# Eight blocks of a hybrid decoder layer on one core: the handover between blocks, the places of the stages, and the split of the V sums between TensorE and VectorE

### What does this kernel compute?

```python
def decoder_layer(x, p, wkv_prev, shift_prev, lp):
    proj = rmsnorm(x, norm_mix_g) @ w_in
    ya, wkv_new, shift_new = rwkv_group(proj[..., :P_A], ...)   # recurrent attention, 8 heads of 64
    yc, v_rows = chunk_mlp(proj[..., P_A:], ...)
    x = x + jnp.concatenate([ya, yc], axis=-1) @ w_out
    x = x + peer_ffn(rmsnorm(x, norm_ffn_g), peer_wq, peer_subkeys, peer_u, peer_v)
    gate = jax.nn.sigmoid(rmsnorm(x, norm_ple_g) @ ple_gate_w)
    return x + (p @ ple_w) * gate, wkv_new, shift_new, v_rows

def peer_ffn(h, wq, subkeys, U, V):
    q = (xt @ wq).reshape(T, PEER_HEADS, 2, D_HALF)
    sc = jnp.einsum('thcd,cnd->thcn', q, subkeys)
    sv, si = lax.top_k(sc, PEER_TOPK)
    ...                                   # the best 16 of the sums of pairs give eidx and gate
    u_rows = jnp.take(U, e_b, axis=0)
    act = gelu(jnp.einsum('tkd,td->tk', u_rows, x_b)) * g_b
    v_rows = jnp.take(V, e_b, axis=0)
    return jnp.einsum('tk,tkd->td', act, v_rows)
```

### What was edited?

`handoff` for the next block is now called at the end of an iteration, ahead of `finish`, and waits there for the last U product. PE_SHARE gives TensorE 61 of a block's 128 V sums (before, 74): of units 22 to 25 one of four instead of two, of units 26 and 27 one instead of four, of unit 31 one instead of four; VectorE gets 67 instead of 54. SPREAD and many stage weights are new, which moves the stages against the expert steps. The score product of a query group is issued behind the first piece of the next group's weights instead of behind its last, and ScalarE evacuates the scores ahead of the next query. In the attention halves, the masking of MrbT and MrkT on VectorE and the product TX on TensorE in levels 1 and 3 get a stage of their own, "keep". In the tail, TensorE and ScalarE turn the embedding rows one stage earlier, and ScalarE copies the embedding products two stages later.

```diff
--- before.py
+++ after.py
@@ -55,10 +55,10 @@
 NU, NV = 8, 8
 UNIT = 4
 UNITS = HK // UNIT
-SPREAD = 123
+SPREAD = 125
 SHIFT_COLS = [slice(c, min(c + 512, PA)) for c in range(0, PA, 512)]
 
-PE_SHARE = {0: 2, 3: 1, 9: 3, 13: 2, 26: 4}
+PE_SHARE = {0: 2, 3: 1, 9: 3, 13: 2, 22: 1, 28: 4, 31: 1}
 MOST_PE = max(PE_SHARE.values())
 RMS_EPS, LN_EPS, GN_EPS = 1e-6, 1e-5, 64e-5
 NEG = -3.0e38
@@ -90,7 +90,7 @@
 NORM = lambda name: [f"{name}_{part}" for part in ("mean", "var", "root", "scale")]
 HALF_STAGES = lambda g: (
     [f"h{g}_{part}" for part in ("turn", "products", "TT", "TI")]
-    + [f"h{g}_{part}{m}" for m in range(1, LEVELS) for part in ("merge", "update")]
+    + [f"h{g}_{part}{m}" for m in range(1, LEVELS) for part in (("merge", "keep", "update") if m in (1, 3) else ("merge", "update"))]
     + [f"h{g}_{part}" for part in ("solve", "SR0", "dS0", "SR1", "dS1", "Y")]
 )
 FRONT_STAGES = (
@@ -155,12 +155,12 @@
 
 
 STAGE_WEIGHTS = {
-    "t_sum": 33, "t_norm": 25, "t_turn": 15, "t_xT": 13, "gate2": 10, "gate": 94, "y_norm": 10, "y": 14, "norm": 12, "norm2": 12,
+    "t_sum": 60, "t_norm": 40, "t_turn": 50, "t_xT": 13, "gate2": 10, "gate": 94, "y_norm": 10, "y": 14, "norm": 12, "norm2": 34,
     "turn": 15, "xT": 14, "win5": 55, "win": 108, "ln_mean": 26, "ln_var": 20, "ln_root": 5, "ln_scale": 30, "shift": 19, "lora": 55,
     "lora_add": 22, "kk": 34, "gmlp": 36, "key": 26, "bonus": 38, "kk_norm": 30, "cum": 18, "hats": 26, "masked_v": 28,
-    "h_turn": 42, "h_products": 32, "h_TT": 38, "h_TI": 42, "h_merge": 48, "h_update": 18, "h_update5": 8, "h_solve": 28,
-    "h_SR": 14, "h_dS": 14, "h_Y": 14, "gn_mean": 20, "gn_var": 16, "gn_root": 5, "gn_scale": 24, "gn_bonus": 18, "gn_gate": 20,
-    "wout2": 8, "wout": 98, "xn2": 16, "x2T": 18, "q": 45, "top": 14, "topb": 14, "ctop": 18, "soft": 10,
+    "h_turn": 42, "h_products": 32, "h_TT": 38, "h_TI": 42, "h_merge1": 30, "h_merge3": 30, "h_keep": 18, "h_merge": 48, "h_update": 18, "h_update5": 8, "h_solve": 28,
+    "h_SR": 14, "h_dS": 14, "h_Y": 14, "gn_mean": 4, "gn_var": 14, "gn_root": 2, "gn_scale": 6, "gn_bonus": 4, "gn_gate": 18,
+    "wout2": 8, "wout0": 175, "wout1": 130, "xn2": 16, "x2T": 30, "q0": 150, "q1": 60, "q": 45, "top": 14, "topb": 14, "ctop": 18, "soft": 10,
     "digita": 14, "digitb": 14, "digitc": 14, "expert": 14, "Ltop": 8, "Ltopb": 8, "Lctop": 10, "Lsoft": 8,
     "Ldigita": 8, "Ldigitb": 8, "Ldigitc": 8, "Lexpert": 8,
 }
@@ -422,7 +422,6 @@
         def drive(front, tail, late, expert, finish, handoff, peer_sample, eng):
 
             def iteration(i, has_tail, has_peer):
-                handoff(i)
                 names = stages_of(i, has_tail, has_peer)
                 run = play(by_turns(*([tail(i)] if has_tail else []), *([late(i - 1)] if has_peer else []), front(i)), names)
                 before = [sum(stage_weight(name) for name in names[:k]) for k in range(len(names))]
@@ -437,6 +436,7 @@
                 for _ in run:
                     done += 1
                 assert done == total
+                handoff(i + 1)
                 if has_peer:
                     finish(i)
             iteration(0, False, False)
@@ -444,7 +444,6 @@
             for i in range(2, NB):
                 iteration(i, True, True)
             iteration(NB, True, True)
-            handoff(NB + 1)
             run = play(tail(NB + 1), TAIL_STAGES)
             for name in TAIL_STAGES:
 
@@ -907,10 +906,10 @@
                                 last.then_inc(used, 1)
                             if piece == 0 and g:
                                 release(i, f"wq{g - 1}", f"q{g - 1}")
+                                keys(i, g - 1, n)
                         filled(i, f"q{g}", last)
                     else:
                         release(i, f"wq{g - 1}", f"q{g - 1}")
-                    if g:
                         keys(i, g - 1, n)
                 if not prompt:
 
@@ -965,6 +964,8 @@
                     heads4(i, f"X{g}{m}", lambda b, h, hh: mm(hd(b, h), hd(MT[g], h), hd(TIg, h), start=True, stop=True), g)
                     after_read(pe, i, f"X{g}{m}")
                     heads4(i, f"TXt{g}{m}", lambda b, h, hh: mm(hd(b, h), hd(XXg, h), hd(TTg, h), start=True, stop=True), g)
+                    if m in (1, 3):
+                        yield f"h{g}_keep{m}"
                     if m < LEVELS - 1:
                         heads4(i, f"TX{g}{m}", lambda b, h, hh: mm(hd(b, h), hd(TTg, h), hd(XXg, h), start=True, stop=True), g)
                 yield f"h{g}_solve"
@@ -1009,12 +1010,13 @@
                 j = i - 2
                 n = NS if isinstance(i, int) and j == NB else P
 
-                yield "t_norm"
+                yield "t_sum"
                 pe.wait_ge(sig("p_loaded"), 16 * j + 16)
                 b = take(pe, i, "t_pT")
                 settle(pe)
                 turn(b[:, 0:n], ptile[0:n, 0:P])
                 filled(i, "t_pT", turn(b[:, P:P + n], ptile[0:n, P:2 * P]))
+                yield "t_norm"
                 after_read(pe, i, "t_pT")
                 w = [wpiece(pe, i, "ple", k) for k in range(2)]
                 for c in range(2):
@@ -1207,11 +1209,11 @@
                     has_read(i, f"x2T{k}", fn(xT[:, 4 * k:4 * k + 4, 0:n], b[:, 0:4 * n].rearrange("p (k t) -> p k t", k=4), ACT.Copy))
                 for g in range(PAIRS + 1):
                     yield f"q{g}"
+                    if g:
+                        evac(i, f"sc{g - 1}", sc_all[0:n, (g - 1) * 512:g * 512], 512, n)
                     if g < PAIRS:
                         b = see(act, i, f"q{g}")
                         has_read(i, f"q{g}", fn(query(g)[:, :, 0:n], b[:, :].rearrange("p (c t) -> p c t", c=4)[:, :, 0:n], ACT.Copy))
-                    if g:
-                        evac(i, f"sc{g - 1}", sc_all[0:n, (g - 1) * 512:g * 512], 512, n)
                 yield "soft"
                 soft(i, n, 0)
                 if not prompt:
@@ -1246,16 +1248,18 @@
             def tail(i):
                 j = i - 2
                 n = NS if isinstance(i, int) and j == NB else P
+                yield "t_sum"
+                b = see(act, i, "t_pT")
+                has_read(i, "t_pT", fn(loraT[:, 0:2, 0:n], b[:, 0:2 * P].rearrange("p (k t) -> p k t", k=2)[:, :, 0:n], ACT.Copy))
                 yield "t_norm"
                 act.wait_ge(sig("x2_ready"), j + 1)
                 rms_root("n3", n, 6)
-                b = see(act, i, "t_pT")
-                has_read(i, "t_pT", fn(loraT[:, 0:2, 0:n], b[:, 0:2 * P].rearrange("p (k t) -> p k t", k=2)[:, :, 0:n], ACT.Copy))
-                evac(i, "ple0", uv[0:n, 0:512], 512, n)
-                evac(i, "ple1", uv[0:n, 512:1024], 512, n)
                 yield "t_turn"
                 act.wait_ge(sig("n3_rs"), j + 1)
                 fn(z[0:n, :], x[0:n, :], ACT.Copy, scale=st[0:n, 8:9]).then_inc(sig("t_xn_ready"), 1)
+                yield "t_xT"
+                evac(i, "ple0", uv[0:n, 0:512], 512, n)
+                evac(i, "ple1", uv[0:n, 512:1024], 512, n)
                 for c in range(2):
                     yield f"gate{c}"
                     evac(i, f"gate{c}", xn_gate(c)[0:n, :], WC, n, ACT.Sigmoid)
@@ -1629,11 +1633,9 @@
                 has_read(i, f"M{g}", put(TIg, m_pairT[:, :], b[:, :]))
                 keep("MakT")
                 for m in range(1, LEVELS):
-                    yield f"h{g}_merge{m}"
-                    if m == 1:
-                        keep("MrbT")
-                    if m == 3:
-                        keep("MrkT")
+                    if m in (1, 3):
+                        yield f"h{g}_keep{m}"
+                        keep("MrbT" if m == 1 else "MrkT")
                     yield f"h{g}_update{m}"
                     if m < LEVELS - 1:
                         b = see(ve, i, f"TX{g}{m}")
@@ -1670,6 +1672,7 @@
             def handoff(i):
 
                 if not isinstance(i, int) or 0 < i <= NB:
+                    wait_pos(ve, sig("u_used"), (i - 1) * HK)
                     v.tensor_copy(pgate[:, 0:HK // 2], gate[:, 0:HK // 2])
                     v.tensor_copy(px[:, :], xn2[:, :]).then_inc(sig("handed"), 1)
                     ve.wait_ge(sig("handed"), i)
```

### What does the profiler show before the change?

One profiled execution on the slowest core, in us unless ns is written; L12 is line 12 of the kernel. 1 busy time (PEld: TensorE's weight loads), 2 busy tenths in 40 slices (PEclk: granted clock), 3 DMA queues, 4 the chain that ended last, 5 costly groups with the idle time before them and its releaser, 6 DMA issues. The chain is left out here.

```text
span 4013.9 us, 39400 instructions
## 1 busy us (share of the span) xinstructions
PE 3003.8 (75%) x11794; PEld 1696.7 (42%) x11794; DVE 2943.2 (73%) x6405; ACT 867.0 (22%) x1753; POOL 2167.1 (54%) x2142
## 2 busy tenths in 40 slices
PE   6757788778777787778776887778777888753775
PEld 3743455235542455336532455236533555211431
DVE  1458886788569886788579876888579876888582
ACT  1111311322122312321121212231122211220112
POOL 1016665567446764567456654567456654465440
PEclk9878899889999899989999899989999899976688
DMA  5069999999999999999999999999999999998975
GB/s 165 18 226 387 363 371 381 390 390 386 349 341 415 375 379 386 377 388 364 368 368 416 366 374 359 381 396 369 356 371 416 357 376 363 370 356 299 360 278 196
DMA packets 453858, 1399.44 MB, mean 349 GB/s; under 512 B 44129, under 2 KB 55681, under 8 KB 453650
## 3 DMA queue, kind: packets, MB, share of 16 engines
q0 software_dynamic: 297216, 1082.26, 69.6%
q1 hardware_dynamic: 156434, 314.66, 21.2%
HBM read 1386.84 MB, written 9.93 MB: 348 GB/s over the span
## 5 line engine op out<-in xcount | busy, mean ns | idle before, releaser
L704 POOL DMA_INDIRECT uring<-in_peer_u_dram,eidx x1024 | 1059.8, 1035 | 1073.6 <-DVE ph L1749 539.7
L1047 PE MATMUL peer_acc<-vring,dg 128*128 128x512 f32 x2368 | 1230.5, 665 | 334.0 <-ACT dg L1095 318.0
L716 POOL DMA_INDIRECT vring<-in_peer_v_dram,eidx x1024 | 1071.5, 1046 | 673.1 <-PE peer_acc L1047 370.4
L1749 DVE CUSTOM_DVE_ANT_0 uring<-uring,peer_x 128x1024 f32<-128x1024 f32 x1024 | 1232.8, 1215 | 57.0 <-DMA uring<-in_peer_u_dram,eidx 33.0
L1047 PEld LDWEIGHTS peer_acc<-vring,dg 128*128 128x128 f32 x2368 | 477.4, 213 | 934.7 <-issue 531.6
L799 PE MATMUL bank<-wbuf,xT 128*128 128x512 f32 (+3 forms) x1440 | 662.8, 604 | 188.9 <-DMA wbuf<-in_w_in_dram 127.5
L1742 DVE SCALAR_TENSOR_TENSOR accv<-vring,pact,accv 128x1024 f32<-128x1024 f32 x424 | 545.4, 1286 | 47.1 <-issue 44.1
L799 PEld LDWEIGHTS bank<-wbuf,xT 128*128 128x128 f32 (+1 forms) x1440 | 256.2, 186 | 580.1 <-issue 277.1
L904 PE MATMUL bank<-xT,wbuf 128*128 128x128 f32 (+1 forms) x2304 | 291.2, 283 | 64.4 <-DMA wbuf<-in_peer_wq_dram 61.7
L904 PEld LDWEIGHTS bank<-xT,wbuf 128*128 128x128 f32 x2304 | 282.7, 202 | 89.2 <-DMA wbuf<-in_peer_wq_dram 74.4
L1095 ACT ACTIVATE dg<-ident,pact 128x128 f32<-128x128 f32 x592 | 200.5, 392 | 488.0 <-DVE pact L1730 474.4
(11 more groups left out here) (295 smaller groups left out, 3168.7 us busy)
## 6 DMA issues: line engine op xcount, KB each, us to landing
wbuf<-in_w_in_dram SPq DMA_DIRECT2D x198, 512.0 KB, 11.8
wbuf<-in_peer_wq_dram SPq DMA_DIRECT2D x144, 512.0 KB, 9.0
wbuf<-in_w_out_dram SPq DMA_DIRECT2D x72, 512.0 KB, 8.4
wbuf<-in_ple_gate_w_dram SPq DMA_DIRECT2D x72, 512.0 KB, 6.8
uring<-in_peer_u_dram,eidx POOLq DMA_INDIRECT x1024, 7.1
vring<-in_peer_v_dram,eidx POOLq DMA_INDIRECT x1024, 7.1
wbuf<-in_ple_w_dram SPq DMA_DIRECT2D x18, 512.0 KB, 11.4
ms<-in_shift_mu_dram SPq DMA_DIRECT2D x9, 896.0 KB, 11.5
```

Source lines behind the costliest of these rows:

```text
L704: gp.indirect_dma_start(uring[:, s, :], None, peer_u, expert_rows(n, j)).then_inc(sig(f"u{s}_full"), 16)
L716: gp.indirect_dma_start(vring[:, s, :], None, peer_v, expert_rows(n, j)).then_inc(sig(f"v{s}_full"), 16)
L1047: last = mm(acc[c][:, :], dg[:, n % 2, at, :], vring[:, s, c * 512:(c + 1) * 512], start=(n + at == 0), stop=(n == UNITS - 1 and j == pe_e ...
L1749: v.tensor_tensor_reduce(out=uring[:, s, :], in0=uring[:, s, :], in1=px[:, :], scale=1.0, scalar=0.0, op0=ALU.mult, op1=ALU.add, accum_out ...
```

### How fast was the old version?

| what | value |
|---|---|
| median of 3 runs | 4017.14 us (4015.83 to 4039.15) |
| the profiled execution | 4015.68 us, span 4013.9 us |
| PE busy | 3003.8 us (75%) |
| DVE busy | 2943.2 us (73%) |
| ACT busy | 867.0 us (22%) |
| POOL busy | 2167.1 us (54%) |
| moved by DMA | 1399.44 MB, mean 349 GB/s |
| granted TensorE clock, mean | 0.892 |
| copy of the block's input at the handover (DVE, line 1674), 8 times | first at 280.0 us, last at 3400.6 us |

### What was predicted before the run?

The fixed order, with VectorE waiting while U rows lie ready, was taken to set the pace, no engine being full. Half of 38.2 us of waits (19) less 6 gives 13 us an iteration, about 104 over eight: 3913 us, between 3830 and 4015.

### Did it help?

Run time went down by 1.2%.

The changed kernel takes 3973.16 us (median of three, 3967.8 to 3979.46), against 4017.14 us before. The ratio is 0.9878, with a 95% interval of 0.9841 to 0.9914: it is 1.2% faster. An iteration, from one copy of the block's input to the next, takes (3373.9 - 278.3) / 7 = 442.2 us; before it was 445.8 us. Seven iterations give 25 us of the 42.6 us by which the span fell; 16 us more lie behind the last copy, in the last iteration and the tails.

A forecast was written before the change was run, and what follows sets the result against it.

The forecast's parts named there:

- 13 us in each of eight iterations: Whole kernel: 19 us recovered less 6 us for added V sums, about 104 us over eight iterations.
- the likeliest case: Whole kernel: faster by over 1%, chance 0.74; within 1% had 0.17 and slower 0.09.
- the price: VectorE: 13 more V sums, 16.7 us an iteration, a third landing where VectorE is full, counted as 6 us.
- 38.2 us of VectorE's waits: Waits in an iteration for scores 15.3, output projection 9.2, TensorE's sum 6.81 and turned tail input 6.94 us.
- The recovered half: Of 38.2 us of waits, half was taken as lost to fuller DMA and new waits, leaving 19 us.
- VectorE's slack from 1977 to 2017 us: Units 22 to 27, with ten of 13 added V sums: VectorE is slack, busy 21.1 of 40 us.
- the four waits: VectorE's waits for first scores, output projection, TensorE's sum and turned tail input at the handover, together 38.2 us an iteration.
- a tenth as free: DMA engines: 347 to 379 GB/s now against 416 reached in two 40 us stretches, so about a tenth is spare.
- the way to the slower side: DMA really limits at 0.97 and new weights crowd the busy first half: 8 us lost an iteration, 4080 us; slower 0.09.
- TensorE's relief: Moved V sums take 19 us off TensorE, which has 101 busy of 120 us ahead and feeds projection and scores.

### Why was the prediction right in direction and wrong in size?

The prediction was 3913 us, 104 us below the kernel before, as 13 us in each of eight iterations; measured were 44 us less. Its range, 3830 to 4015 us, held the time, and faster was the likeliest case.

**The main cause.** The new weights take expert steps away from the attention's end, and the rows that are not fetched there have to be fetched elsewhere, where for 240 of 442 us the DMA engines run at their best rate of about 417 GB/s already. Counted as DMA time lost against that rate, the change fills 19.3 us of holes in an iteration, at the handover, at the output projection and scores, and at the choice of experts. It opens 14.5 us of new ones, 10.0 of them between the recurrent attention's last small products and the start of the output projection. In that stretch of VectorE's program five U products lie in 35.1 us instead of eight in 32.7, and the DMA rate is 283 GB/s instead of 341. With the weights of the gn stages (the attention's group norm and gate) and of the output projection's two stages put back and all the rest of the change kept, seven lie there, the stretch moves 381 GB/s, and the kernel takes 3896.31 us, 3.1% below the kernel before instead of 1.2%.

**The step that missed: the price.** The prediction summed 38.2 us of VectorE's waits, took half as recovered (19 us), and set 6 us against it, a third of the V sums that VectorE gets. The price of 6 us is the term that failed. In DMA time it was 14.5 us, and it was of another kind; 4.8 us are left of the 19.3, where the prediction kept 13, and the iteration became 3.6 us shorter. The V sums cost nothing that shows: with them put back on TensorE the kernel took 3996.25 us, 0.7% below the kernel before, so it was no faster than the changed one. The price was the expert steps. A block has 128 of them; each that fills a wait at the output projection or the scores has to be taken from another stage. The prediction counted the places that got steps and not the places that gave them, though the diff shows them: the gn weights fall from 103 to 48 in sum, and those of the output projection's two stages rise from 196 to 305. Between the attention's small products and the output projection the schedule has six steps where it had nine.

**The recovered half: a number met by luck.** 19.3 us of DMA time came back, and the prediction had 19. But it reckoned in waits of VectorE, of which 31.5 of 38.2 us went, and its half already allowed for new waits. Part of the 19.3 us (2.1) lies at the choice of experts, which was not among its waits. It had also read VectorE's slack from 1977 to 2017 us, while the U products of the units with ten of the thirteen moved V sums run at 1898 to 2003 us; VectorE was slack there as well, busy 76 of the 120 us up to 2017.

**Waits are not time.** Two of the four waits left the list and the others shrank, 31.5 us an iteration in all, and the iteration became 3.6 us shorter. The wait for the output projection shows it best: over seven iterations it fell from 74.1 to 36.3 us with the change, and with the gn and output projection weights put back it was 69.5 us again, in the kernel that is faster than both.

**How far the DMA engines really are the limit.** The prediction took a tenth as free and named the ceiling as the way to the slower side. Both hold in part. The changed kernel runs at 415 to 418 GB/s for some 240 of 442 us, where nothing can be won without moving less. With half of each V row gathered, the kernel before took 3939.67 us and the changed one 3825.22, so the change was worth 114.5 us instead of 44. So part of its gain is hidden by the load of the transfers. The ceiling is not the only limit: the lighter transfers would save 80 us an iteration at 417 GB/s, an estimate from 34 MB less, and saved 19.2. The Trainium skill's HBM Reference (section "Specifications (TRN2)") gives about 425 GB/s for a core that streams alone, bounded by its 16 DMA engines; the traces agree, whose slices of 20 us, in every kernel, stay at or below 421 GB/s.

**TensorE's relief.** The prediction took 19 us off TensorE ahead of the projection. TensorE's busy time did fall (3003.8 to 2899.4 us), and the clock granted to it fell too, from 0.892 to 0.867 of full speed: its projection products took 640 instead of 604 ns on the mean. With the V sums put back on TensorE and the rest kept the clock was 0.881 to 0.887. In the new hole it was 0.79, before 0.91, and that does not come from the V sums, as it was 0.78 there with them put back. The clock does not make the hole by itself: with both groups of weights back, one iteration had 0.65 in that stretch, seven U products and still 344 GB/s. But it can undo what more steps bring. With only the gn weights put back eight U products lie in the stretch, and the kernel still took 3972.0 us, because in four of six iterations TensorE ran the chain of small products at 0.52, and the stretch took 48.2 us instead of 34.5. The traces show two levels, 1.00 and 0.50 in short stretches, as the Trainium skill's TensorE: Matmul & The Clock Gate (section "What's actually happening") has it, 2.4 and 1.2 GHz. What made the clock fall in the new hole was not isolated.

**What stays open.** Which of the tail's changes closed the handover was not run alone. It was not the order of the handoff (with the old order 3985.92 us, and no hole there), nor the split of the V sums. At the scores, the new weights and the earlier score product were not told apart. The 4.5 us lost anew in the mixing and the first part of the attention go with four expert steps fewer there (70 instead of 74), as every weight that rises takes steps from all other stages; with the output projection's weights alone back the loss there is 15.4 us, as before, but no run changed that alone.

### What carries over to other kernels?

When a fixed number of background steps is spread over the stages of a foreground program, moving steps into a wait takes them from elsewhere: list the steps that each stage has before and after, and look for the longest time without one. Weights that share one sum make this easy to miss, as raising one lowers the share of all others. Compare that gap with what the ring buffers hold; here eight pairs of a U and a V row, 2.5 us of transfer a pair. Where a transfer engine has a ceiling, keep a ledger of what each stretch loses against the best rate seen, and judge a change by that sum rather than by the waits of one engine.

### What did the runs show of the hardware beyond what was expected?

- All 16 DMA engines together moved 415 to 418 GB/s for over 100 us on end, gathers of 4 KB rows and weight loads mixed. Over the whole of the changed kernel, which runs at that rate for longer, a gathered U row took 10.7 us in the median to land; before, it took 7.1.
- With the gn weights alone put back, the granted TensorE clock fell from 1.00 to 0.50 in the midst of small products (64x64) that left no idle time in the records, and stayed there for 34 us, through the rest of that chain. A V sum took 3.78 us there instead of 1.98. The same program had 0.87 in the same stretch in other iterations.
- Fewer V sums on TensorE went with a lower mean clock (0.892 to 0.867 with the whole change; 0.881 to 0.887 with the sums put back). 104.4 us of its busy time were saved, where 13 x 8 sums of 1.9 us are 198 us.
